# Keys of both layers and one convolution product by 512-column matmuls over high and low halves, in a two-layer decoder trunk

**Profile.** One profiled execution on the slowest core, in us unless ns is written; L12 is line 12 of the kernel. 1 busy time (PEld: TensorE's weight loads), 2 busy tenths in 40 slices (PEclk: granted clock), 3 DMA queues, 4 the chain that ended last, 5 costly groups with the idle time before them and its releaser, 6 DMA issues.

```text
span 810.5 us, 12197 instructions
## 1 busy us (share of the span) xinstructions
PE 803.8 (99%) x4640; PEld 699.4 (86%) x4640; DVE 651.1 (80%) x1164; ACT 520.8 (64%) x834; POOL 32.2 (4%) x54
## 2 busy tenths in 40 slices
PE   9999999999999999999999999999999999999997
PEld 7988898889888888888899889888998888888885
DVE  6899996778777999996387999858788489999753
ACT  7847866568556767766365487655866577776441
POOL 1200000100010000000010000001001000000000
PEclk9999999999999999999999999999999999999999
DMA  8755345482573556556566443447545545655751
GB/s 320 270 177 165 127 131 192 146 267 78 190 237 136 160 186 202 200 180 222 178 223 229 144 152 129 154 134 226 190 137 182 176 131 182 207 182 183 232 184 53
DMA packets 40602, 145.72 MB, mean 180 GB/s; under 512 B 4616, under 2 KB 4768, under 8 KB 40544
## 3 DMA queue, kind: packets, MB, share of 16 engines
q1 hardware_dynamic: 38448, 138.30, 52.0%
q0 software_dynamic: 1936, 6.55, 2.5%
q10 hardware_dynamic: 160, 0.09, 0.0%
HBM read 143.87 MB, written 1.05 MB: 179 GB/s over the span
## 4 chain that ended last, share of the span: by engine, by line
PE 98%; issue 1%; DMA 0%; DVE 0%; ACT 0%; DVEq 0%; POOLq 0%; POOL 0%
PE acc L1771 8%; PE acc L1737 5%; PE acc L1739 5%; PE acc L1738 5%; PE psCD L1771 5%; PE acc L1781 4%; PE acc L1754 4%; PE acc L1834 4%; PE psAB L1771 4%; PE acc L1836 4%; PE acc L1835 4%; PE acc L1755 4%; PE acc L1756 4%; PE psAB L1739 3%; PE psAB L1737 3%; PE psAB L1738 3%
## 5 line engine op out<-in xcount | busy, mean ns | idle before, releaser
L1046 DVE TENSOR_TENSOR wlo<-raw,whi 128x1024 fp32r<-128x1024 f32 x240 | 287.4, 1218 | 67.8 <-ACT whi L603 66.7
L603 ACT ACTIVATE whi<-raw 128x1024 fp32r<-128x1024 f32 x240 | 249.8, 1057 | 115.0 <-PE acc L1739 44.3
L1771 PE MATMUL acc<-xT,whi 128*128 128x512 f32 x288 | 89.0, 390 | 0.0
L1771 PEld LDWEIGHTS acc<-xT,whi 128*128 128x128 f32 x288 | 54.1, 188 | 11.8
L1616 DVE SCALAR_TENSOR_TENSOR KT<-V,par,KT 128x255 f32<-128x255 f32 (+1 forms) x144 | 59.9, 477 | 2.1 <-ACT KT L984 1.5
L1781 PE MATMUL acc<-xT,wlo 128*128 128x256 f32 x288 | 58.0, 283 | 0.0
L1334 DVE SCALAR_TENSOR_TENSOR arena<-arena,par 128x256 f32<-128x256 f32 x120 | 50.2, 477 | 0.8 <-ACT arena L813 0.8
L1754 PE MATMUL acc<-xT,whi 128*128 128x256 f32 x176 | 50.7, 288 | 0.0
L1771 PE MATMUL psCD<-xT,whi 128*128 128x512 f32 x160 | 50.0, 393 | 0.0
L1755 PE MATMUL acc<-xT,whi 128*128 128x256 f32 x176 | 49.8, 283 | 0.0
L522 POOL TENSOR_TENSOR stat<-stat 128x1 f32<-128x1 f32 x30 | 21.9, 733 | 700.6 <-DVE stat L1194 401.0
(11 more groups left out here) (357 smaller groups left out, 2073.0 us busy)
## 6 DMA issues: line engine op xcount, KB each, us to landing
raw<-stream_dram SPq DMA_DIRECT2D x256, 512.0 KB, 4.1
gpost<-gain_dram POOLq DMA_DIRECT2D x6, 512.0 KB, 5.5
gpre<-gain_dram POOLq DMA_DIRECT2D x5, 512.0 KB, 6.3
h<-x_dram SPq DMA_DIRECT2D x4, 256.0 KB, 5.7
memn<-mem_dram SPq DMA_DIRECT2D x2, 512.0 KB, 9.2
out_dram<-h SPq DMA_DIRECT2D x4, 256.0 KB, 2.0
cst<-const_dram SPq DMA_DIRECT2D x1, 896.0 KB, 6.4
pww<-pw_dram POOLq DMA_DIRECT2D x2, 256.0 KB, 5.5
```

Of the source, the lines that this page charges most:

```text
L603: act.activation(home(g)[0], raw[:, s * GW:(s + 1) * GW], ACT.Copy).then_inc(w_hi.sem, 1)
L1046: dve.tensor_tensor(lo, raw[:, cols], hi.bitcast(F32), ALU.subtract).then_inc(w_lo.sem, 1)
L1771: e = pe.matmul(up_halves(j, c), whi[:, cols], both, start=k == 0, stop=k == KC - 1)
```

**Timings so far.**

| what | value |
|---|---|
| time, median of 3 runs (lowest to highest) | 812.01 us (811.95 to 812.57) |
| the profiled execution: its own time, span | 812.46 us, 810.5 us |
| busy: TensorE matmul, VectorE, ScalarE | 803.8 us (99%), 651.1 us (80%), 520.8 us (64%) |
| chain of waits, share of TensorE | 98% |
| granted TensorE clock, mean | 0.998 |
| L1754 to L1756, one 256-column matmul | 0.283 to 0.288 us busy |
| L1771, one 512-column matmul | 0.39 us busy |
| one VectorE operation on 128x512 out of PSUM (L1407, L1411) | 0.68 to 0.69 us |
| two ScalarE copies of 128x512 out of PSUM (L715, layer 1) | 1.09 us |
| VectorE in layer 1, from the first tap after 445.60 us to the end of the rotation of the local keys | no idle time |
| VectorE in layer 0, 38.95 us to the end of the same rotation | no idle time |

**Reference program.**

```python
# D_MODEL 1024, SEQ 256, N_MEM 256, DEPTH 2
def hybrid_mixer(h, positions, w_in, cv_w, cv_b, ..., w_out):
    u = h @ w_in
    sb = u[..., :o1].reshape(b_, s_, 3, SB_HEADS, HEAD_DIM)
    cv = u[..., o1:o2]                       # 512 columns: value and gate of the convolution
    dl = u[..., o2:].reshape(b_, s_, 3, DL_HEADS, HEAD_DIM)
    a_out = stick_breaking_attention(sb[:, :, 0], sb[:, :, 1], sb[:, :, 2])
    b_out = conformer_conv(cv[..., :CV_WIDTH], cv[..., CV_WIDTH:], ...)
    q = rope(dl[:, :, 0], positions)
    k = rope(dl[:, :, 1], positions)
    c_out = dilated_mixture(q, k, dl[:, :, 2])   # local (windowed) attention, 8 heads
    return jnp.concatenate([a_out, b_out, c_out], axis=-1) @ w_out

def conformer_conv(val, gate, ...):
    g = val * jax.nn.sigmoid(gate)
    c = causal_depthwise_conv(g, cv_w, cv_b)     # 31 taps
    ...

def memory_cross_attention(h, mem_n, wq, wk, wv, wo):
    k = (mem_n @ wk).reshape(b_, -1, X_HEADS, X_HEAD_DIM)
    ...
```

**Modification.** A new `joined_product` takes, for each feature chunk, one 512-column matmul over high and low inputs and one 256-column matmul with the low weights. It makes the first half of the cross-attention keys in both layers and the convolution's product in layer 1. Each chunk now fills a whole PSUM bank, so four banks are used instead of two: ScalarE copies the low halves out, and VectorE adds the high halves to them. To lay the memory's halves side by side, `mT_hi` and `mT_lo` become one tile. In layer 0 the flips of the local queries move from ahead of the product for the local keys to its middle. The local scores of pairs 2 and 3 move behind the values of pairs 0 and 1 on TensorE, and ScalarE's and VectorE's orders follow. One low-part operation of the feed-forward's input (`input_lo(2, 0)`) goes ahead of an output step.

```diff
@@ -173,8 +173,8 @@
         xT_part = lambda part: xT[:, :].rearrange("p (k s n) -> p s k n", s=2, k=KC)[:, part]
         oT_hi = sb("oT_hi", KC * SEQ, F32R)
         oT_lo = sb("oT_lo", KC * SEQ, F32R)
-        mT_hi = sb("mT_hi", KC * SEQ, F32R)
-        mT_lo = sb("mT_lo", KC * SEQ, F32R)
+        mT = sb("mT", 2 * KC * SEQ, F32R)
+        mT_hi, mT_lo = mT[:, 0:KC * SEQ], mT[:, KC * SEQ:2 * KC * SEQ]
         memn = sb("memn", TOK * D)
         KT_at = -(-nc.sbuf_base // 32) * 32
         KT = sb("KT", KC * SEQ)
@@ -324,7 +324,7 @@
         gain0_cols = signal("gain0_cols", 0, before=1)
         root_spread = signal("root_spread", 0, before=1)
         root_row_in = signal("root_row_in", 0, before=1)
-        gate_scaled = signal("gate_scaled", 0, before=1)
+        gate_scaled = signal("gate_scaled", 1)
         x0_hi_rest = signal("x0_hi_rest", 0, before=1)
         x0_tr = signal("x0_tr", 0, before=1)
         gpre_in = signal("gpre_in", 3, unit=16)
@@ -355,6 +355,8 @@
         y_ms = signal("y_ms", 3 * TOK)
         y_rs = signal("y_rs", 3 * TOK)
         KT_in = signal("KT_in", 4)
+        keys_lo_in = signal("keys_lo_in", 2)
+        conv_lo_in = signal("conv_lo_in", 0)
         V_in = signal("V_in", 2 * TOK)
         cv_sig = signal("cv_sig", 1)
         gpad_zero = signal("gpad_zero", 1)
@@ -769,11 +771,17 @@
                     act.activation(sb_w[c], tt, ACT.Exp).then_inc(a_ready.sem, 1)
 
 
+                def keys_low(pairs):
+                    act.wait_ge(w_used.sem, w_used.at(l, g_wk0 + PER_TILE))
+                    for b, banks in enumerate(pairs):
+                        dst = KT[:, b * 2 * SEQ:(b + 1) * 2 * SEQ].rearrange("p (c n) -> p c n", c=2)
+                        act.activation(dst, banks[:, :, SEQ:2 * SEQ], ACT.Copy).then_inc(keys_lo_in.sem, 1)
+
                 g_wk0, g_dlq, g_cv = first_groups(l)
                 if l:
                     input_hi(0, 0)
                     split(6)
-                    transposed_in(KT[:, 0:4 * SEQ], psAB, g_wk0 + PER_TILE, KT_in)
+                    keys_low((psA, acc2[1]))
                     split(g_dlq + PER_TILE - 1)
                     input_hi(0, 1)
                 else:
@@ -791,18 +799,18 @@
                     act.wait_ge(trig_arg.sem, 1)
                     act.activation(trig[:, :], trig[:, :], ACT.Sin).then_inc(trig_ready.sem, 1)
                 split(g_cv + PER_TILE - 1 + AHEAD)
-                if l:
-                    act.wait_ge(w_used.sem, w_used.at(l, g_cv + PER_TILE))
                 def columns(dst, ready, arrived):
                     for t in range(TOK):
                         act.wait_ge(ready.sem, ready.at(l, t + 1))
                         act.activation(dst[:, :, t * P:(t + 1) * P], blocks(psCD[t]), ACT.Copy).then_inc(arrived.sem, 1)
 
                 if l:
-                    act.activation(sig, accs[1][1][:, :], ACT.Sigmoid).then_inc(cv_sig.sem, 1)
-                else:
-                    act.wait_ge(gate_scaled.sem, 1)
-                    act.activation(sig, sig, ACT.Sigmoid).then_inc(cv_sig.sem, 1)
+                    act.wait_ge(w_used.sem, w_used.at(l, g_cv + PER_TILE))
+                    act.wait_ge(gpad_zero.sem, gpad_zero.at(l, 1))
+                    act.activation(by_half(sig), psA[:, :, SEQ:2 * SEQ], ACT.Copy).then_inc(conv_lo_in.sem, 1)
+                    act.activation(gpad[:, :, CV_K - 1:CV_K - 1 + SEQ], acc2[1][:, :, SEQ:2 * SEQ], ACT.Copy).then_inc(conv_lo_in.sem, 1)
+                act.wait_ge(gate_scaled.sem, gate_scaled.at(l, 1))
+                act.activation(sig, sig, ACT.Sigmoid).then_inc(cv_sig.sem, 1)
                 if l:
                     columns(dqT, q_tr, dqT_in)
                 else:
@@ -816,7 +824,7 @@
 
                 if not l:
                     split(g_wk0 + PER_TILE - 1 + AHEAD)
-                    transposed_in(KT[:, 0:4 * SEQ], psAB, g_wk0 + PER_TILE, KT_in)
+                    keys_low((psA, psC))
                     columns(dqT, q_tr, dqT_in)
                 split(G_DLV + 1 + AHEAD)
                 columns(dkT, kr_tr, dkT_in)
@@ -835,17 +843,17 @@
                 scale_pair(0)
                 split(G_SBQK + 1 + AHEAD)
                 exp_pair(1)
-                split(G_SBQK + 2 + AHEAD)
                 p_columns(0)
                 scale_pair(1)
+                mixed_hi(4, o_done, 1, attended)
+                split(G_SBQK + 2 + AHEAD)
                 exp_pair(2)
-                split(G_SBQK + 3 + AHEAD)
-                mixed_hi(4, o_done, 1, attended)
                 p_columns(1)
                 scale_pair(2)
+                split(G_SBQK + 3 + AHEAD)
+                mixed_hi(5, o_done, 2, attended)
+                p_columns(2)
                 exp_pair(3)
-                p_columns(2)
-                mixed_hi(5, o_done, 2, attended)
                 if l:
                     transposed_in(sbT.rearrange("p c n -> p (c n)"), [a[:, :] for a in accs[0]], G_SBQK + PER_TILE, sbT_in)
                 else:
@@ -1243,8 +1251,8 @@
                     norm_input(l, 2, 0)
                     norm_scale(l, 2, 0, 2)
                     split(G_UP + 3)
+                    input_lo(2, 0)
                     first(1)
-                    input_lo(2, 0)
                     split(G_UP + 5)
                     second(1)
                     add_output(1, 1)
@@ -1369,10 +1377,17 @@
                     dve.tensor_tensor(view(tt), psA[:, :, 0:AW], view(zs), ALU.add).then_inc(t_ready.sem, 1)
 
 
+                def keys_summed(pairs):
+                    for b, banks in enumerate(pairs):
+                        dst = KT[:, b * 2 * SEQ:(b + 1) * 2 * SEQ].rearrange("p (c n) -> p c n", c=2)
+                        dve.wait_ge(keys_lo_in.sem, keys_lo_in.at(l, b + 1))
+                        dve.tensor_tensor(dst, banks[:, :, 0:SEQ], dst, ALU.add).then_inc(KT_in.sem, 1)
+
                 g_wk0, g_dlq, g_cv = first_groups(l)
                 if l:
                     input_lo(0, 0)
                     split(g_dlq + PER_TILE - 1)
+                    keys_summed((psA, acc2[1]))
                     input_lo(0, 1)
                     dve.wait_ge(par_in.sem, par_in.at(l, 0))
                     dve.memset(gpad[:, :, 0:CV_K - 1], 0.0).then_inc(gpad_zero.sem, 1)
@@ -1403,8 +1418,12 @@
                 split(g_cv + PER_TILE - 1 + AHEAD)
                 gated_rows = gpad[:, :, CV_K - 1:CV_K - 1 + SEQ]
                 if l:
+                    dve.wait_ge(conv_lo_in.sem, 1)
+                    dve.tensor_tensor(by_half(sig), psA[:, :, 0:SEQ], by_half(sig), ALU.add).then_inc(gate_scaled.sem, 1)
+                    dve.wait_ge(conv_lo_in.sem, 2)
+                    own.link(dve.tensor_tensor(gated_rows, acc2[1][:, :, 0:SEQ], gated_rows, ALU.add))
                     dve.wait_ge(cv_sig.sem, cv_sig.at(l, 1))
-                    dve.tensor_tensor(gated_rows, by_half(accs[1][0][:, :]), by_half(sig), ALU.mult).then_inc(gpad_in.sem, 1)
+                    dve.tensor_tensor(gated_rows, gated_rows, by_half(sig), ALU.mult).then_inc(gpad_in.sem, 1)
                 else:
                     dve.wait_ge(root_row_in.sem, 1)
                     dve.wait_ge(w_used.sem, w_used.at(l, g_cv + PER_TILE))
@@ -1430,6 +1449,7 @@
                     split(g_wk0 + 2 + AHEAD)
                     conv_taps(3, 5)
                     split(g_wk0 + 3 + AHEAD)
+                    keys_summed((psA, psC))
                     conv_taps(5, 7)
                     split(G_DLK + 1 + AHEAD)
                     conv_taps(7, 9)
@@ -1449,18 +1469,18 @@
                 conv_taps(13, 14)
                 split(G_SBQK + 1 + AHEAD)
                 probabilities(1)
+                conv_taps(14, 16)
                 scores_max(2)
-                split(G_SBQK + 2 + AHEAD)
-                conv_taps(14, 16)
                 mixed_lo(1, 4, attended)
                 probabilities(2)
-                scores_max(3)
-                split(G_SBQK + 3 + AHEAD)
-                conv_taps(16, 17)
-                mixed_lo(2, 5, attended)
+                split(G_SBQK + 2 + AHEAD)
                 if not l:
                     dve.wait_ge(w_used.sem, w_used.at(l, G_SBQK + PER_TILE))
                     dve.tensor_tensor(sbT[:, 0:2], by_half(accs[0][0][:, :]), by_token(2), ALU.mult).then_inc(sbT_in.sem, 1)
+                scores_max(3)
+                mixed_lo(2, 5, attended)
+                split(G_SBQK + 3 + AHEAD)
+                conv_taps(16, 17)
                 probabilities(3)
                 conv_taps(17, 19)
                 sb_masked(0)
@@ -1757,6 +1777,28 @@
                                               stop=k == KC - 1 and c % 2 == 1)
                         e.then_inc(w_used.sem, 1)
 
+                def both_halves(rhs, k):
+
+                    if rhs is M:
+                        return mT[:, :].rearrange("p (h n) -> p h n", h=2)[:, :, k * SEQ:(k + 1) * SEQ]
+                    return xT[:, 2 * k * SEQ:2 * (k + 1) * SEQ].rearrange("p (h n) -> p h n", h=2)
+
```

(42 more changed lines are left out.)

**Effect.** New time over old: 1.0051, so slower.

The changed kernel takes 816.51 us (median of 9 runs, 815.38 to 818.45) against 812.01 us (median of 9 runs, 811.60 to 816.38): it is slower, ratio 1.0051 with a 95% interval of 1.0040 to 1.0063. The ratios in this document are not quotients of the medians (here 1.0055). The profiled execution took 815.99 us, its span is 813.9 us against 810.5 us.

What follows compares the result with a forecast made beforehand. TensorE was taken to bound the kernel (busy 803.8 of 810.5 us). 812.0 - 1.25 (products) + 2.1 (layer 1) + 1.3 (layer 0) = 814.2 us, with a little for VectorE idling 814.3 us, range 811.4 to 817.3.

Steps and rivals of the forecast that it cites:

- TensorE bounds the kernel, so only its stream and new waits ahead of it count: Whole kernel: TensorE is busy 803.8 of 810.5 us; gains come only from its stream, costs from waits before it.
- The joined pattern saves 0.013 us per chunk step, 1.25 us in all: Three joined products, 32 chunk steps each: 0.347 instead of 0.36 us per chunk, 1.25 us saved.
- Layer 1: taps and rotation come 2.4 us later, TensorE waits 2.1 us: Layer 1 convolution: copies, sums and table load delay taps and rotation about 2.4 us; TensorE waits about 2.1 us.
- The Sigmoid's table load falls behind the copies: Layer 1, ScalarE: the 1.28 us load, hidden under matmuls, probably falls behind the copies; delay 1.2 us if hidden.
- Layer 0: the key sums delay the rotation, TensorE waits 1.3 us: Layer 0: two 0.68 us key sums enter VectorE's gapless run before the rotation: 1.36 - 0.5 + 0.42 = 1.3 us waiting.
- the term of 0.42 us: Layer 0: the shorter key product brings TensorE 0.42 us sooner, which adds 0.42 us to its wait.
- The scores' new order takes nothing away, and may leave VectorE idle: Local scores, both layers: reordering takes nothing from TensorE; VectorE may idle 1 us per layer, of which little is counted.
- The strongest way to the other side: VectorE's delay is made up before the rotation, no wait appears, only the shorter stream is left: 810.7 us.

Runs made afterwards that it cites:

- the kernel where only the wait of 1.40 us was left in layer 1: Changed kernel plus a one-column Sigmoid ahead of the two copies of layer 1's convolution, loading the table early: 815.57 us, ratio to before 1.0037.

**Why the kernel became slower, as forecast, and where the forecast missed.**

The main cause: the joined products hand work to ScalarE and VectorE (a copy and a sum for every two banks) just ahead of the rotation of the local keys, and TensorE, which had hardly waited before, now waits for VectorE. In layer 0 they also push the flip of the queries back, and what stands behind that flip comes late. With the keys of layer 0 and the convolution of layer 1 put back to three 256-column matmuls the kernel took 811.67 us, against 816.51 us with the change; with the change whole but four taps of the convolution per layer less on VectorE it took 812.53 us.

The prediction was 814.3 us (811.4 to 817.3), slower; 816.51 us came out. The direction and the place of the waits were right, the size was half: 2.3 us slower were forecast and 4.5 us measured. By the timelines the parts add up to 812.0 - 0.2 (products) + 2.7 (layer 1) + 2.2 (layer 0) - 0.7 (scores) = 816.0 us. Step by step:

- *TensorE bounds the kernel, so only its stream and new waits ahead of it count.* Right. TensorE's busy time fell by 0.9 us and VectorE's total rose by only 3.8 us at 80% of the span, and the time still rose by 4.5 us. What decided it was the work without a gap ahead of one flip in each layer.
- *The joined pattern saves 0.013 us per chunk step, 1.25 us in all.* Too large. The number took the starts of 512-column matmuls that follow one another (0.227 us). Where 512- and 256-column matmuls alternate, the wide one costs 0.236 us, a pair 0.353 us and the old three 0.36 us, so the pattern alone saves some 0.7 us. The first matmul behind the product for the keys also starts late, 0.42 us after the last in layer 0 and 0.34 us in layer 1, against 0.12 us before. In layer 0 its low weights were ready only 0.05 us ahead of it: the flips of the queries, which had stood in between, were moved. The three products together went from 34.61 to 34.43 us: 0.2 us gained.
- *Layer 1: taps and rotation come 2.4 us later, TensorE waits 2.1 us.* Right in mechanism, a little small. Counted from the end of the convolution product, the rotation ends 2.8 us later, the flips wait 0.83 and 1.40 us, and the stretch grew by 2.7 us. With this product put back alone the kernel took 813.80 us, 2.7 us less.
- *The Sigmoid's table load falls behind the copies.* Right: it moved from under the matmuls to behind the copies, 1.28 us. With the table loaded ahead of them the kernel took 815.57 us, 0.9 us less, and the stretch up to the flips 1.0 us less. The Trainium skill, page "ScalarE: Activation LUTs", section "What ACT_TABLE_LOAD costs", gives about 1283 ns for the load, as the trace shows, and about 1380 ns of drain besides. The trace doesn't show the drain: the load begins 0.02 us behind the copy and the Sigmoid 0.01 us behind the load.
- *Layer 0: the key sums delay the rotation, TensorE waits 1.3 us.* Missed in part. The sums did delay the rotation, by 1.2 us. But the term of 0.42 us for TensorE coming sooner by the shorter product didn't exist, since that product took 0.1 us more (11.61 us). The prediction gave no price to the moved flips of the queries. The sums were late for them: TensorE waited 0.86 us there. And ScalarE copies the flipped queries ahead of its next splits. With the flips moved to the middle of the product, ScalarE stood still for 6.34 us, VectorE missed a high part for 1.23 us, and further waits of 0.2 us each followed for low weights and at the flip of the keys. With four taps per layer left out, so that VectorE had time to spare, the wait of 0.86 us was gone, but ScalarE still stood still for 5.48 us and the small waits stayed: the stretch from the keys to the end of the flips took 19.11 us, against 20.20 us with the change and 18.02 us before. So about half of layer 0's cost isn't VectorE's load; that it is the moved flips is read from the timelines, and no run moves them alone. The stretch grew by 2.2 us; with these keys put back alone the kernel took 814.34 us, 2.2 us less.
- *The scores' new order takes nothing away, and may leave VectorE idle.* It does take something away, 0.33 us per layer on TensorE (25.75 to 25.41 us): six flips cost about 0.17 us less with a product behind them than with scores behind them. VectorE's new idle time of 0.6 us in layer 1 is followed by no wait of TensorE.
- *Not in the prediction: the clock behind a wait.* In four of nine executions the mean granted clock was 0.996 or 0.997 and the time 817.5 to 818.5 us; in the other five it was 0.998 or 0.999 and the time 815.4 to 816.5 us. A trace of the kernel with layer 0's keys put back shows what that can be: behind layer 1's late flips TensorE runs at 1.2 GHz for 3.4 us, which costs 1.6 us. The kernel with the order of the scores put back has the changed kernel's two waits (0.83 and 1.40 us) and a granted clock of 0.50 there too. For the changed kernel itself this is inferred, since the execution that was profiled doesn't have it, and the mean alone doesn't say where the clock fell: with both parts undone one execution of 812.26 us has a mean of 0.997 from 3.4 us at 0.50 near its start. It may explain part of why the medians differ by 4.5 us and the two traces by 3.4 us.

The strongest way to the other side, a delay of VectorE that is made up before the rotation, didn't happen: in layer 1 VectorE has no idle time between the first tap and the end of the rotation in which it could, and in layer 0 its only idle time there is the missing high part's.

**What to carry to other kernels.**

Before work is moved from the engine that bounds the kernel to a helper, look up in the timeline where the helper runs without a gap and how far its last result leads the consumer: here the lead was 0.2 to 0.5 us, and of 2.5 and 2.8 us of delay (counted from the end of the product ahead) all but that lead went into the span, though VectorE was idle for a fifth of it. When a step of one engine is moved back, look at what stands behind its consumer in the consumer's own order: a copy that waits holds up all splits behind it. Take the cost of a matmul from a row with the same neighbours. Two close waits of TensorE can cost more than their length: in two of three profiled executions that had them the clock fell there.

**What the runs showed of the hardware.**

- 512- and 256-column float32r matmuls in turn start 0.236 and 0.117 us apart in the mean; 512-column ones alone 0.227 us, 256-column ones alone 0.12 us.
- The matmul behind the last of six flips started 0.20 us later where it was the first of the scores, and 0.03 us later where it was the first of a product.
- Waits of 0.55 and 1.40 us of TensorE, with four transposes between them, were followed by 3.4 us at half the clock in one profiled execution; of two executions with waits of 0.83 and 1.40 us there, one had the half clock and one didn't. In the kernel where only the wait of 1.40 us was left in layer 1, the mean granted clock stayed at 0.999 in all five runs, which are few.
- The load of the Sigmoid's table ran right ahead of the Sigmoid in ScalarE's order. Before the change it began at 441.76 us, though the product that the Sigmoid reads ended only at about 443.3 us. After the change it stood behind the two copies placed in front (445.76 us), which had run without a load of their own.
